# Moving a unit's value products behind the next unit's first transposes on TensorE

## The chip, the cores and the metric

The kernel runs on one core of one Trainium2 chip. Its time is the device time of one execution in microseconds. The profile and the trace come from one further execution, whose instructions were recorded with their start, duration, engine and line. Engines are named as in the profile: PE (TensorE, matmuls and transposes), DVE (VectorE), ACT (ScalarE), POOL (GpSimd), SP (SyncE, which issues DMAs).

## What is computed

An encoder of two layers is run for 1024 prompt frames and 64 sample frames that have 256 cached frames before them. Layer 0 has two mixers side by side, sparse attention (kind "a") and latent attention ("b"); layer 1 has forgetting attention ("c") and stick-breaking attention ("d"). After each pair of mixers come an output projection and a convolutional feed-forward block. Only the part behind the scores matters here:

```python
# a: softmax over the chosen keys, b: softmax with a chunk mask
# c (forgetting)
logits = q @ k.T * HEAD_DIM ** -0.5 + cq - ck        # causal mask
out = softmax(logits) @ v
# d (stick-breaking)
z = q @ k.T * HEAD_DIM ** -0.5                        # strictly causal mask
log_1m = where(mask, log_sigmoid(-z), 0)
after = cumsum(log_1m, reverse=True) - log_1m
out = where(mask, exp(log_sigmoid(z) + after), 0) @ v
```

Each mixer has 8 heads of 64. All is float32.

## The kernel before

All four mixers run through one function, `attention`, each as a stage of its own: latent attention from about 302 us, sparse from 508 us, forgetting from 1692 us, stick-breaking from 2008 us. The work is cut into 36 units. A unit is a pair of heads p (0 to 3) and a tile t of 128 queries (0 to 7) or the 64 sample queries (t = 8). Unit (p, t) has 128(t+1) keys, the sample's has 320. For kinds "b", "c" and "d" the order is pair after pair, t from 0 to 8; for "a" it is `SAMPLE_LAST` (L882): t 0 to 5 of pairs 0 and 1, then 6 and 7 of both, then t 0 to 7 of pairs 2 and 3, then the four sample units.

For each unit PE makes the scores of both heads (`scores`, L1109) in one or two chunks of up to 512 keys, into PSUM banks `S`. Other engines turn them into probabilities in SBUF. PE then transposes these in groups of up to four blocks of 128 keys: `transposed(i, 0)` takes blocks 0 to 3 of both heads, `transposed(i, 1)` blocks 4 to 7 if the unit has them (L1171). The groups go to three PSUM banks `TP` in turn and are copied to SBUF as `pt`, of which there are two sets. `products` (L1181) multiplies `pt` by the values into `O`, which is one PSUM bank, and a copy brings `O` to its place in SBUF (`output`).

Each engine has a program of its own and takes it in order; the programs meet at semaphores. PE's order in round i is written out in the loop at L1209: the first transposes of unit i, the first chunk of scores of a later unit i+ahead, the second transposes of unit i, the second chunk of scores, and then the products of unit i-1. `ahead` is 2 for "a" and "c" and 3 for "b" and "d". Before `products(i)` PE waits for the copies of that unit's transposes and, with `o_out`, until the output copies of all units before it are done:

```python
if i:
    pe.wait_ge(o_out, FROM + i)
for by in ("act", "dve"):
    if groups.copied(i, by):
        pe.wait_ge(copied[by], FROM + groups.copied(i, by))
```

`scores(i, c)` waits until the last use of its bank has been read: by both maxima of that unit on DVE (`max_done`) or, in stick-breaking, by its sigmoids on ACT (`taken_done`).

For "a" and "c" DVE's round i is: its half (head 1) of the copies of both groups of transposes of unit i, a reciprocal for unit i+1 (`over_sum`), the two maxima of unit i+2 (`peak`, L1362, which needs all scores of that unit), then `output(i-1)` (L1410), then a reciprocal for unit i+2. In the sparse stage steps of the key selection stand behind that in some rounds. ACT makes the exponentials and copies head 0; POOL multiplies the exponentials by the reciprocals (L1103), and the transposes wait for this.

For "d" ACT's round i is `output(i-2)` (L1281), the copies of `transposed(i, 0)` for both heads, the sigmoids of the first chunk of unit i+3 (L1270 and L1275), the copies of `transposed(i, 1)`, the sigmoids of the second chunk. DVE makes for each unit two scans and two multiplications (L1394, L1404). Kind "b" also has `expanded`, which for the other kinds does nothing; its output copies stand on ACT.

Of the kernel before, what the change touches and what calls it, by code (L numbers as in the profile page):

```python
# [134 lines left out]
def key_tile(t):  # L135

    return (P * (t + 1), 0) if t < NT else (PAST + DEC, SEQ)
# [732 lines left out]
def queries(t):  # L870
    return DEC if t == NT else P


def blocks(t, g):

    w = key_tile(t)[0]
    return [(b, min(P, w - b * P)) for b in range(4 * g, min(4 * g + 4, (w + P - 1) // P))]
# [9 lines left out]
class Units:  # L887
# [5 lines left out]
    def chunks(self, i):  # L893

        w = key_tile(self.order[i][1])[0]
        return [(0, 0, 512), (1, 512, w - 512)] if w > 512 else [(i % 2, 0, w)]
# [70 lines left out]
def attention(nc, dram, consts, kind, src, home, fetch=None, soon=None):  # L967

    ident, ident_bf = consts["ident"], consts["ident_bf"]
    stick, mla, fox, dsa = kind == "d", kind == "b", kind == "c", kind == "a"  # L970
# [15 lines left out]
    with Phase(nc, f"att_{kind}", "sync") as ph:  # L986
# [75 lines left out]
        def values(p, h, b, r):  # L1062

            if mla:
                return v[p % 2][0:r, b, h * HD:(h + 1) * HD]
            if dsa:
                return src["v"][0:r, b, h * HD:(h + 1) * HD]
            return src["v"][0:r, b, p * P + h * HD:p * P + (h + 1) * HD]
# [37 lines left out]
        def _(pe):  # L1106
# [48 lines left out]
            def piece(i, x, what, a, j):  # L1155
                n = queries(order[i][1])
                tp = TP[x % TPB]
                if x >= TPB:
                    pe.wait_ge(copied[groups.copied_by[x - TPB]], FROM + groups.place[x - TPB])
                if what == "x":  # L1160
                    if j == 0:
                        pe.wait_ge(w_in[a % 2], FROM + 16 * (a // 2 + 1))
                    last = expand(a, j, tp)
                else:
                    pe.wait_ge(prob_ready[a], FROM + i + 1)
                    for b, r in blocks(order[i][1], j):
                        last = tt.transpose(tp[0:r, (b % 4) * P:(b % 4) * P + n],
                                            prob[i % ring][a][0:n, b * P:b * P + r], ident[0:n, 0:n])
                last.then_inc(tp_ready, 1)

            def transposed(i, group):  # L1171
                for x, (what, a, j) in groups.of[i]:
                    if what == "t" and j == group:
                        piece(i, x, what, a, j)

            def expanded(i):
                for x, (what, a, j) in groups.of[i]:
                    if what == "x":
                        piece(i, x, what, a, j)

            def products(i):  # L1181
                p, t = order[i]
                n, s, w = queries(t), i % 2, key_tile(t)[0]
# [5 lines that stand above are left out]
                if mla and t == 0:  # L1189
                    for j in range(6, 9):  # L1190
                        x = groups.jobs[p, j]
                        pe.wait_ge(copied[groups.copied_by[x]], FROM + groups.place[x])
                for g in range(2):
                    for b, r in blocks(t, g):
                        for h in range(2):
                            last = tt.matmul(O[h * HD:(h + 1) * HD, 0:n], values(p, h, b if t < NT else NT + b, r),
                                             pt[s][h][0:r, b, 0:n], start=(b == 0), stop=(b * P + r == w))
                last.then_inc(pv_done, 1)
# [10 lines left out]
            for i in range(n_units):  # L1209
                for c in range(2):  # L1210
                    transposed(i, c)
                    if i + ahead < n_units and c < len(chunks(i + ahead)):
                        scores(i + ahead, c)
                if i:
                    expanded(i)
                    products(i - 1)
            products(n_units - 1)
# [1893 lines left out]
```

## Time and profile before

| | us |
|---|---|
| median of three runs (3003.99 to 3009.82) | 3007.67 |
| the profiled execution | 3008.22 |
| its span in the profile | 3006.4 |
| PE busy in the span | 2833.9 (94%) |
| DVE busy | 2018.3 (67%) |
| ACT busy | 1412.2 (47%) |
| POOL busy | 532.4 (18%) |

The span is the time from the first to the last recorded instruction; the execution's own time is 1.8 us longer. A busy time is that of instructions only: waits are idle time. Starts in a timeline are microseconds from the start of the span. Instructions of the same kind that follow one another are merged into one line of a timeline with their count, and `<-` in square brackets says what ended the idle time before it.

### The profile page before, as it was taken

To read this page: it belongs to the slowest core of one execution; us is meant where nothing else is said; L and a number is where in the kernel's file an instruction comes from. 1 tells how busy PE (TensorE), PEld (TensorE's weight loads), DVE (VectorE), ACT (ScalarE), POOL (GpSimd) and SP (SyncE) were. 2 spreads that over 40 slices of the span, in tenths; PEclk is the share of its full clock that TensorE was granted. 3 is DMA by queue.
4 is the path that set the end of the run, shared out by engine and by line. 5 is a ranking of instruction groups with operands and counts; after the bars stand their busy time and mean duration, and the time that the engine had idled before them with its cause. 6 is when DMAs were issued, how large, how long until landed. Compare 5 with 4: busy or idle time off the path is not lost. (4 is left out here: it accounts for less than half of the span.)

```text
span 3006.4 us, 49479 instructions
## 1 busy us (share of the span) xinstructions
PE 2833.9 (94%) x18462; PEld 2368.9 (79%) x18462; DVE 2018.3 (67%) x3648; ACT 1412.2 (47%) x2850; POOL 532.4 (18%) x410
## 2 busy tenths in 40 slices
PE   8986997999999999899999899999899999999998
PEld 6762564668899999788799566865688999998787
DVE  5447999865867776677631565139857777767777
ACT  5335996552444344433243455348724444444333
POOL 0000222420011110465000231000000111114551
PEclk9996999999999999999999999999999999999999
DMA  4111001021233323654411201120112333326442
GB/s 154 46 36 29 14 14 50 2 65 67 75 97 104 107 97 96 235 172 129 168 51 46 92 2 53 56 77 2 58 74 61 101 109 99 104 91 227 154 130 103
DMA packets 203120, 259.04 MB, mean 86 GB/s; under 512 B 27100, under 2 KB 132180, under 8 KB 202900
## 3 DMA queue, kind: packets, MB, share of 16 engines
q1 hardware_dynamic: 202900, 256.10, 25.8%
q8 instruction: 139, 2.28, 0.3%
q14 instruction: 81, 0.66, 0.1%
HBM read 177.90 MB, written 77.64 MB: 85 GB/s over the span
## 5 line engine op out<-in xcount | busy, mean ns | idle before, releaser
L247 PE MATMUL X<-up_th,high 128*128 128x272 f32 x1232 | 356.4, 289 | 4.1 <-ACT up_U L2287 2.9
L249 PE MATMUL X<-up_th,low_r 128*128 128x272 f32 x1232 | 355.2, 288 | 0.0
L247 PEld LDWEIGHTS X<-up_th,high 128*128 128x128 f32 x1232 | 232.2, 188 | 8.3 <-ACT up_U L2287 6.1
L2248 POOL TENSOR_TENSOR up_sum<-up_U 128x512 f32<-128x512 f32 x20 | 33.4, 1669 | 1131.9 <-DVE up_U L2399 1131.9
L249 PEld LDWEIGHTS X<-up_th,low_r 128*128 128x128 f32 x1232 | 231.9, 188 | 0.0
L2381 DVE SCALAR_TENSOR_TENSOR up_cv<-up_G,tap,up_cv 128x1024 f32<-128x1024 f32 (+1 forms) x176 | 130.3, 782 | 136.9 <-ACT up_cv L2296 135.3
L247 PE MATMUL up_x<-up_th,up_high 128*128 128x272 f32 x704 | 202.9, 288 | 1.4 <-DVE up_low_r L1859 1.4
L249 PE MATMUL up_x<-up_th,up_low_r 128*128 128x272 f32 x704 | 203.7, 289 | 0.0
L248 PE MATMUL X<-sums_r,high 128*128 128x272 f32 x528 | 152.0, 288 | 0.0
L247 PE MATMUL up_y<-up_th,up_high 128*128 128x272 f32 x528 | 151.9, 288 | 0.0
L249 PE MATMUL up_y<-up_th,up_low_r 128*128 128x272 f32 x528 | 151.6, 287 | 0.0
L2795 DVE TENSOR_TENSOR xres<-X,xres 128x1024 f32<-128x1024 f32 x80 | 97.4, 1222 | 72.1 <-PE X L249 72.1
L247 PE MATMUL X<-w_hi_p_r,a_hi_p_r 128*128 128x512 f32 x352 | 137.9, 392 | 0.0
L249 PE MATMUL X<-w_hi_p_r,a_lo_p_r 128*128 128x512 f32 x352 | 137.8, 391 | 0.0
L248 PE MATMUL X<-w_lo_p_r,a_hi_p_r 128*128 128x512 f32 x352 | 137.7, 391 | 0.0
L247 PEld LDWEIGHTS up_x<-up_th,up_high 128*128 128x128 f32 x704 | 132.9, 189 | 1.8 <-DVE up_low_r L1859 1.8
L2692 ACT ACTIVATE w_hi_p_r<-b_f 128x1024 fp32r<-128x1024 f32 x54 | 57.0, 1056 | 161.0 <-POOL b_f L2751 41.9
L249 PEld LDWEIGHTS up_x<-up_th,up_low_r 128*128 128x128 f32 x704 | 132.5, 188 | 0.0
L2770 DVE TENSOR_TENSOR a_lo_p_r<-a_lo_p_f,a_hi_p_r 128x1024 fp32r<-128x1024 f32 x64 | 107.6, 1689 | 10.6 <-ACT a_hi_p_r L2696 10.6
L1859 DVE TENSOR_TENSOR up_low_r<-up_low,up_high 128x1024 fp32r<-128x1024 f32 (+1 forms) x66 | 109.9, 1664 | 1.3 <-ACT up_high L1849 0.6
L1849 ACT ACTIVATE up_high<-up_low 128x1024 fp32r<-128x1024 f32 (+1 forms) x66 | 79.2, 1203 | 64.2 <-DVE up_low L1840 64.2
L2736 POOL TENSOR_TENSOR w_lo_p_r<-b_f,w_hi_p_r 128x1024 fp32r<-128x1024 f32 x38 | 102.2, 2692 | 37.1 <-ACT w_hi_p_r L2692 37.0
(581 smaller groups left out, 8665.6 us busy)
## 6 DMA issues: line engine op xcount, KB each, us to landing
scratch_a<-up_U SPq DMA_DIRECT2D x44, 544.0 KB, 2.7
low<-in_w_up_dram SPq DMA_DIRECT2D x44, 512.0 KB, 5.1
up_low<-in_w_up_dram SPq DMA_DIRECT2D x44, 512.0 KB, 4.9
scratch_s<-up_sum SPq DMA_DIRECT2D x80, 256.0 KB, 2.0
b_f<-in_w_down_dram SPq DMA_DIRECT2D x40, 512.0 KB, 4.4
a_lo_p_f<-scratch_s SPq DMA_DIRECT2D x40, 512.0 KB, 4.2
a_lo_p_f<-scratch_a SPq DMA_DIRECT2D x30, 512.0 KB, 4.5
scratch_att<-out_x SPq DMA_DIRECT2D x16, 512.0 KB, 2.6
```

What stands on the lines that cost most here:

```text
L247: nc.tensor.matmul(out, lh, rh, start=first, stop=False, skip_group_check=on_top)
L248: nc.tensor.matmul(out, lh, rl, start=False, stop=False, skip_group_check=on_top)
L249: return nc.tensor.matmul(out, ll, rh, start=False, stop=last, skip_group_check=on_top)
L1849: nc.scalar.activation(high[:, j0:j1], raw[:, j0:j1], ACT.Copy).then_inc(hi, 1)
L1859: nc.vector.tensor_tensor(low[1][:, j0:j1], low[0][:, j0:j1], high[:, j0:j1].bitcast(F32), ALU.subtract).then_inc(lo, 1)
L2248: g.tensor_tensor(t0, a21, a22, ALU.add).then_inc(pair_summed, 1)
L2381: last = v.scalar_tensor_tensor(cv[:, t0:t0 + n], G[m % 2][:, g0 + j:g0 + j + n], tap[:, j * NF + m:j * NF + m + 1], cv[:, t0:t0 + n], ALU ...
L2692: s_.activation(slots.split(f"w_hi_{what}"), w_source(what), ACT.Copy).then_inc(w_hi, 1)
L2736: g.tensor_tensor(slots.split(f"w_lo_{what}"), w_source(what), slots.high(f"w_hi_{what}"), ALU.subtract).then_inc(w_lo_pool, 1)
L2770: v.tensor_tensor(slots.split(f"{x}_lo_{what}"), of, slots.high(f"{x}_hi_{what}"), ALU.subtract).then_inc(lo, 1)
L2795: v.tensor_tensor(xs, bank[:, 2 * h:2 * h + 2, :], xs, ALU.add).then_inc(added, 1)
```

## The change

In the loop on PE, for "a", "c" and "d", `products(i-1)` is called after `transposed(i, 0)` and ahead of `scores(i+ahead, 0)`, instead of at the end of the round. For "b" the order stays. The programs of the other engines and all semaphores stay as they are.

```diff
             for i in range(n_units):
                 for c in range(2):
                     transposed(i, c)
+                    if c == 0 and i and not mla:
+                        products(i - 1)
                     if i + ahead < n_units and c < len(chunks(i + ahead)):
                         scores(i + ahead, c)
-                if i:
+                if i and mla:
                     expanded(i)
                     products(i - 1)
             products(n_units - 1)
```

## Rows read from the trace of the kernel before

**Rows 1.** The page: its span, and busy time (share) and instructions by engine.
```profile
span 3006.4 us, 49479 instructions
PE 2833.9 (94%) x18462; PEld 2368.9 (79%) x18462; DVE 2018.3 (67%) x3648; ACT 1412.2 (47%) x2850; POOL 532.4 (18%) x410
```

**Rows 2.** Windows (stretch, length, busy by engine, clock): sparse, forgetting, stick-breaking stages.
```profile
509.50:647.00 137.50, 128.25 (x1148) 83.00 (x1148) 108.56 (x349) 79.95 (x201) 59.41 (x72) 0.98 0.11 28
1694.00:1834.00 140.00, 134.37 (x1251) 92.90 (x1252) 92.86 (x308) 79.70 (x201) 51.85 (x72) 0.99 0.11 45
2010.00:2158.00 148.00, 133.21 (x1220) 86.61 (x1219) 132.50 (x144) 128.61 (x357) 0.00 (x0) 0.99 0.07 26
```

**Rows 3.** PE's waits in these stages: waiter, releaser, us in total, times, longest.
```profile
PE att_a_tp L1167 <- POOL att_a_prob L1103: 5.0, 8, 1.5
PE att_a_s L1128 <- DVE att_a_nm L1362: 2.4, 10, 0.3
...
PE att_c_s L1128 <- DVE att_c_nm L1362: 3.3, 14, 0.3
...
PE att_d_s L1128 <- ACT att_d_prob L1275: 8.2, 12, 1.2
```

**Rows 4.** Timeline, forgetting stage: start, duration, engine, line, instruction, tiles, shape, count.
```profile
1751.78 0.79 PE L1135 MATMUL att_c_s<-c_fk,c_fq 64*128 64x512 f32 x2
...
1752.61 1.22 DVE L1362 CUSTOM_DVE_ANT_0 att_c_prob<-att_c_s,att_c_hidden 128x1024 f32<-128x1024 f32 x1 [0.79 <-PE att_c_s L1135]
...
1753.75 1.09 PE L1167 MATMUL att_c_tp<-ident,att_c_prob 128*128 128x128 f32 x8
...
1754.90 0.08 DVE L1362 DVE_READ_ACCUMULATOR2_ANT att_c_nm<- 128x1 f32 x1
1754.90 0.28 DVE L1410 COPY mixed_c<-att_c_o 128x128 f32<-128x128 f32 x1
...
1755.13 0.54 PE L1128 MATMUL att_c_s<-c_kT,c_qT 64*128 64x320 f32 x2 [0.29 <-DVE att_c_nm L1362]
```

**Rows 5.** Groups by shape, forgetting stage, maxima: busy us, mean ns, idle before.
```profile
L1362 DVE CUSTOM_DVE_ANT_0 att_c_prob<-att_c_s,att_c_hidden 128x1024 f32<-128x1024 f32 x8 | 9.5, 1222 | 3.1 <-PE att_c_s L1135 3.1
...
L1362 DVE CUSTOM_DVE_ANT_0 att_c_prob<-att_c_s,att_c_hidden 128x128 f32<-128x128 f32 x8 | 1.9, 276 | 2.4 <-PE att_c_s L1135 2.4
```

**Rows 6.** Groups by shape, same stage: DVE's copies of transposes, POOL's widest multiplication.
```profile
L1250 DVE COPY att_c_pt<-att_c_tp 128x512 f32<-128x512 f32 x24 | 16.6, 691 | 5.7 <-PE att_c_tp L1167 5.7
...
L1103 POOL TENSOR_SCALAR att_c_prob<-att_c_prob,att_c_rr 128x1024 f32<-128x1024 f32 x8 | 9.0, 1120 | 14.4 <-DVE att_c_rr L1385 14.4
...
L1250 DVE COPY att_c_pt<-att_c_tp 128x384 f32<-128x384 f32 x8 | 4.4, 556 | 4.0 <-PE att_c_tp L1167 4.0
```

**Rows 7.** Timeline of PE, stick-breaking stage: products, transposes and scores with their counts.
```profile
2083.68 1.97 PE L1196 MATMUL att_d_o<-att_d_pt,d_v 128*64 128x128 f32 x32
2085.57 0.44 PE L1167 MATMUL att_d_tp<-ident,att_d_prob 128*128 128x128 f32 x2
2085.94 1.13 PE L1128 MATMUL att_d_s<-d_kT,d_qT 64*128 64x512 f32 x4
...
2090.12 0.44 PE L1196 MATMUL att_d_o<-att_d_pt,d_v 128*64 128x128 f32 x4
```

**Rows 8.** Timeline of ACT, stick-breaking stage: output, copies, next sigmoids.
```profile
2064.95 0.66 ACT L1281 ACTIVATE mixed_d<-att_d_o 128x128 f32<-128x128 f32 x1
2065.10 1.48 ACT L1226 ACTIVATE att_d_pt<-att_d_tp 128x512 f32<-128x512 f32 x2
2066.06 1.51 ACT L1270 ACTIVATE att_d_rest<-att_d_s 128x512 f32<-128x512 f32 x2
```

**Rows 9.** ACT's waits, stick-breaking stage: for the products.
```profile
ACT mixed_d L1281 <- PE att_d_o L1196: 6.6, 11, 1.4
```

**Rows 10.** Windows in the latent stage; the number after POOL's is the granted clock.
```profile
385.00:390.00 5.00, 3.23 (x34) 2.67 (x32) 4.81 (x16) 5.00 (x14) 1.77 (x3) 1.00 0.00 2
390.00:395.00 5.00, 4.67 (x36) 4.11 (x36) 4.33 (x14) 4.93 (x12) 2.45 (x3) 0.66 0.00 0
```

## The prediction

> **What bounds the kernel now.** I read the page's busy times first [rows 1]: PE is busy for 94% of a span of 3006.4 us, so what counts is the time in which PE stands still. The edit reaches three stretches only, one for each mixer that isn't latent attention; I cut the windows from the first scores to the last output copy of each [rows 2]. In the sparse stage (137.5 us) and the forgetting stage (140.0 us) PE is busy for 128.3 and 134.4 us and the next engine, DVE, for 108.6 and 92.9 us: PE bounds both, with 9 and 6 us of idle time. The stick-breaking stage (148.0 us) is another case: PE 133.2, DVE 132.5, ACT 128.6 us, three engines equally full, each held up by the others. Then PE's waits [rows 3]: the scores of unit i+2 wait for DVE's maxima 2.4 us in the sparse stage and 3.3 us in the forgetting one, never over 0.3 us at a time, while in stick-breaking they wait 8.2 us for ACT. The latent stage keeps its old order: 0 us.
>
> The timeline of one large forgetting unit shows why those waits are so short [rows 4]. The scores of the 1024-wide unit end at 1752.57. DVE takes its two maxima from 1752.61, then copies the output O of an older unit at 1754.90, done at 1755.18. PE meanwhile has run a unit's products (up to 1753.75) and the next unit's first transposes (1753.75 to 1754.84), and starts the next scores at 1755.13, after a wait of 0.29 us. So the products are the cover under which DVE finds the maxima.
>
> **What the edit removes, adds and moves.** No instruction is added or dropped. products(i-1), 4 to 32 matmul records, goes from the end of PE's round i to the place behind transposed(i, 0); scores(i+ahead, 0), transposed(i, 1) and scores(i+ahead, 1) queue behind it. It brings its own waits along. The copies of unit i-1 it needs are mostly done. The one that matters is o_out: O is a single bank, and products(i-1) may not start until output(i-2) has emptied it. In DVE's program output(i-2) stands in round i-1 behind both maxima of unit i+1, and those need scores(i+1), the last thing PE does in round i-1. So in the new order PE ends scores(i+1), runs transposed(i, 0), and stands still until two maxima and one copy are through. Behind it in PE's queue are the next scores, for which DVE, ACT and POOL all wait. No DMA, SP or POOL issue is moved.
>
> **Forgetting stage.** The gap from the end of scores(i+1) to the start of products(i-1) is, for the 1024-wide unit, 0.04 (scores end to DVE) + 2.57 (1752.61 to 1755.18) + 0.15 (maxima's end to PE's restart in the old order, 1754.98 to 1755.13) = 2.76 us [rows 4]. With a maximum of d us the gap is 2d + 0.32; d runs from 0.276 at 128 keys to 1.222 at 1024 [rows 5], taken as even steps of about 0.135. Gaps for 128, 256, ... 1024: 0.87, 1.14, 1.42, 1.70, 1.96, 2.23, 2.50, 2.76, and 1.28 for the sample's 320. In it PE does the first transposes of unit i: 0.44 us for two records [rows 7], 1.09 for eight [rows 4], so 0.44, 0.66, 0.87 and then 1.09. What is left is the price: for unit i+1 of 256 up to 1024 keys 0.70, 0.76, 0.83, 0.87, 1.14, 1.41, 1.67, together 7.38 us. Two units of a pair cost more, as DVE is late: where a unit's only scores chunk stands ahead of transposed(i-1, 1), the last thing before the gap is those transposes. For the 320-wide unit that is a copy of 0.56, a reciprocal of 0.16 and 0.1 of signalling, then POOL's 1.12 over 1024 keys [rows 6] and half the transposes, 0.55: 2.5 less 1.09 = 1.45. For the 128-wide one, 0.69 [rows 6] + 0.26 + 0.68 (maxima and output) + 0.15, less 0.45 = 1.33. A pair pays 10.16, four pairs 40.6; the first two units have no products to wait for (less 2.0), and the old waits of 3.3 are swallowed: **+35 us**. Without the two late cases it is 27.
>
> **Sparse stage.** Same queues and prices in its own order (0 to 5 twice, 6 and 7 twice, 0 to 7 twice, the four sample units): the 384- to 768-wide units four times 3.60 = 14.4, three of 256 behind late copies 4.65, three of 128 3.9, four each of 896 and 1024 12.3, the sample 4.8: 40 us. Off go 2.4 of old waits and half of the 5.0 in which the transposes wait for POOL [rows 3], since a gap covers them: **+35**, 27 without the late cases. The selection steps that DVE does for the first ten units lie behind output and beside PE's products and scores: nothing, or up to 2 us if that cover is short.
>
> **Stick-breaking stage.** The output copy stands on ACT here, at the head of round i: output(i-2), the copies of transposed(i, 0), then the sigmoids of scores(i+3, 0) [rows 8]. The gain first: ACT's waits for O, 6.6 us [rows 9], go, since products are now done half a round earlier. But the products now wait for output(i-2), which stands behind all sigmoids of unit i+2, and the scores for which ACT waits next stand behind the products. This closes a loop: output, products(i-1), scores(i+3, 0), sigmoids, output. ACT's gap in it is 0.15 of signalling + products (0.44 for 4 records to 1.97 for 32) + scores (1.13 for a 512 chunk of both heads) [rows 7] less the copies, about 1.0 (2065.10 to 2066.06) [rows 8]. For products of 20 records and the 128 to 320-wide scores I take 1.31 and 0.64 to 0.93 by scale. Units 0 to 8 give 1.7, 1.0, 1.05, 1.15, 1.35, 1.4, 1.3, 1.75, 2.55: 13.25 a pair, 53 in all, less 1.7 for the first unit and 5.6 for the last three, which have no scores to delay: 45.7. ACT's old idle time is 148.0 - 128.6 = 19.4 [rows 2], which this replaces: **+26**. The lower end is 0, if DVE, as full as ACT, is the true bound and the gaps fall into time that ACT had anyway; the upper is 35, if the other waits come on top. I take 26, as the loop contains no DVE work.
>
> **The sum.** 35 + 35 + 26 = 96 us on the profiled execution's 3008.2 us (span 3006.4, 1.8 around it; the median of the runs is 3007.67, half a microsecond less): **3104 us**.
>
> **A page against the change.** The granted clock is 0.98 or 0.99 in all three stages [rows 2], so the high one of 1.2 and 2.4 GHz nearly throughout. In the latent stage, PE was busy for 3.23 of 5 us and in the next 5 us the grant was 0.66 [rows 10]. After the edit PE's share in the three stages would be some 75 to 78% (128.3 of 172, 134.4 of 175, 133.2 of 174). The Trainium skill, TensorE: Matmul & The Clock Gate, section "A second HAM failure mode: psum-queue depth-cycling", says that frequent small pauses between groups of matmuls make the clock swing between its two levels, and that throughput then falls through the swings. By that rule the forecast would be too low. The latent stage agrees in that place; whether the shorter pauses here do the same, no row of before shows.
>
> **The rivals.**
> A: products fill the old waits and O is free in time. That decides where the gap 2d + 0.32 is below the 1.09 of the first transposes, so under d = 0.385, or some 230 keys. The 128-wide unit alone is there. If it held everywhere, 2.4 + 3.3 + 8.2 = 13.9 us of waits for the next scores [rows 3] would be filled: 2994, faster. For it: in stick-breaking these waits are real and up to 1.2 us long. Against it: DVE's copy lands at 1755.18, when PE would be ready at 1753.7 [rows 4].
> B: sparse and forgetting pay, stick-breaking doesn't, since DVE bounds it: 3008 + 70 = 3078. For it: DVE's 132.5 of 148; against it: the loop above.
> C: all three pay and the clock falls too. A stretch of 5 us at 0.66 loses 5 x 0.34 = 1.7 us; once a pair in three stages, 12 of them are 20 us: 3124.
> D: the edit changes nothing that lasts (O's release is signalled otherwise than I read): 3008.
>
> **How the numbers follow.** Forecast 3104: 0.62. A 0.06, B 0.15, C 0.14, D 0.03. The range goes from 27 + 27 + 4 = 58 us more (no late copies, stick-breaking nearly free) to C with 14 more for signalling that I priced too short: 3066 to 3138; it leaves out A and D and a little of C. A measurement of this kernel tells apart about 0.2%, 6 us. Faster by more: 0.06; within: 0.03; slower by more: 0.91.
>
> **What would show it.** In the changed profile PE's wait for the output copy (L1196 in the sparse and forgetting stages, for DVE L1410) should come up to some 35 us each, and the waits for the maxima vanish. In stick-breaking ACT's waits for scores should rise and those for O vanish, and PE should wait for ACT's output copy. Stages outside the three should keep their lengths. A forgetting stage below 165 us would refute the price of the gap; a stick-breaking stage of 148 us or less the loop; a grant under 0.95 in a stage would speak for C.

## The result and the profile after

The changed kernel takes 3111.82 us (median of four runs, 3108.07 to 3113.51) against 3008.07 us before: a ratio of 1.0345, with a 95% interval from 1.0327 to 1.0363. The forecast was 3104 us, range 3066 to 3138. The span grew by 105.3 us and PE's busy time by 12.3 us (compare [rows 1]), so some 93 us of the cost are PE standing still. The page of the changed kernel, span and busy times:

```profile
span 3111.7 us, 49479 instructions
PE 2846.2 (91%) x18462; PEld 2370.1 (76%) x18462; DVE 2022.8 (65%) x3648; ACT 1410.2 (45%) x2850; POOL 534.2 (17%) x410
```

The three stages, measured from the first of the matmuls of no use that open a stage on O to the start of its last output copy, in us:

| stage | before | after | difference | forecast |
|---|---|---|---|---|
| sparse | 137.9 | 168.5 | +30.6 | +35 |
| forgetting | 140.9 | 176.9 | +36.0 | +35 |
| stick-breaking | 148.8 | 188.6 | +39.8 | +26 |

The rest of the program kept its length: from the end of the sparse stage to the start of the forgetting one it was 1046.5 us both times, and from the end of the forgetting stage to the start of the stick-breaking one 175.0 and 174.2 us. Windows of the three stages after the change (columns as in [rows 2]); the number after POOL's is the granted clock (the grant), as a share of the high level:

```profile
508.70:676.70 168.00, 130.16 (x1147) 82.19 (x1148) 109.19 (x349) 79.14 (x201) 59.63 (x72) 0.98 0.09 23
1723.70:1900.00 176.30, 136.91 (x1252) 91.79 (x1253) 91.97 (x308) 79.12 (x201) 52.09 (x73) 0.99 0.09 35
2075.00:2263.00 188.00, 145.41 (x1220) 92.65 (x1218) 133.82 (x144) 128.05 (x357) 0.00 (x0) 0.90 0.05 21
```

The clock stayed at its high level nearly throughout in the first two and not in the third, where PE's busy time rose by 12 us for the same instructions. PE's waits in the sparse, forgetting and stick-breaking stages after the change (waiter, releaser, us in total, times, longest):

```profile
PE att_a_o L1196 <- DVE mixed_a L1412: 20.4, 26, 1.3
PE att_a_tp L1167 <- POOL att_a_prob L1103: 16.0, 20, 1.6
...
PE att_c_o L1196 <- DVE mixed_c L1412: 26.6, 27, 1.5
PE att_c_tp L1167 <- POOL att_c_prob L1103: 12.7, 9, 1.6
...
PE att_d_o L1196 <- ACT mixed_d L1283: 36.6, 27, 2.1
PE att_d_tp L1167 <- ACT att_d_pt L1228: 5.1, 10, 0.7
```

The waits of the scores for the maxima [rows 3] are gone from the list, and the products' wait for the output copy, 0.3 to 0.4 us before, leads it in each stage. Beside the waits for the maxima, PE had only these in the forgetting stage before:

```profile
PE att_c_tp L1167 <- POOL att_c_prob L1103: 1.4, 1, 1.4
PE att_c_o L1196 <- DVE mixed_c L1410: 0.4, 1, 0.4
```

The same large forgetting unit as in [rows 4] shows the mechanism: timeline of the changed kernel.

```profile
1795.69 0.80 PE L1135 MATMUL att_c_s<-c_fk,c_fq 64*128 64x512 f32 x2
...
1796.43 1.19 PE L1167 MATMUL att_c_tp<-ident,att_c_prob 128*128 128x128 f32 x8
1796.52 1.23 DVE L1364 CUSTOM_DVE_ANT_0 att_c_prob<-att_c_s,att_c_hidden 128x1024 f32<-128x1024 f32 x1 [0.79 <-PE att_c_s L1135]
...
1798.82 0.08 DVE L1364 DVE_READ_ACCUMULATOR2_ANT att_c_nm<- 128x1 f32 x1
1798.82 0.29 DVE L1412 COPY mixed_c<-att_c_o 128x128 f32<-128x128 f32 x1
...
1799.15 1.53 PE L1196 MATMUL att_c_o<-att_c_pt,c_v 128*64 128x128 f32 x24 [1.53 <-DVE mixed_c L1412]
```

The scores end at 1796.49, the output copy behind the two maxima ends at 1799.11, the products start at 1799.15: a gap of 2.66 us, with 1.53 of it PE's pure wait. Before, products ran in that place.

### The profile page after: what moved, and what is told of

The parts are those of the page before. It is cut to its first block and busy times, and to the rows that moved or that the text cites. A ratio compares the mean times of both kernels' runs of the same rounds, so it can differ in the third digit from the quotient of the medians.

```text
span 3111.7 us, 49479 instructions
## 1 busy us (share of the span) xinstructions
PE 2846.2 (91%) x18462; PEld 2370.1 (76%) x18462; DVE 2022.8 (65%) x3648; ACT 1410.2 (45%) x2850; POOL 534.2 (17%) x410
## 5 line engine op out<-in xcount | busy, mean ns | idle before, releaser
L247 PE MATMUL X<-w_hi_p_r,a_hi_p_r 128*128 128x512 f32 x352 | 137.3, 390 | 0.0
L249 PE MATMUL X<-w_hi_p_r,a_lo_p_r 128*128 128x512 f32 x352 | 137.3, 390 | 0.0
L248 PE MATMUL X<-w_lo_p_r,a_hi_p_r 128*128 128x512 f32 x352 | 137.3, 390 | 0.0
L249 PEld LDWEIGHTS up_x<-up_th,up_low_r 128*128 128x128 f32 x704 | 132.5, 188 | 0.0
L1396 DVE TENSOR_TENSOR_SCAN att_d_left<-att_d_rest 128x128 f32<-128x128 f32 (+8 forms) x72 | 89.5, 1283 | 51.0 <-ACT att_d_rest L1272 51.0
L2738 POOL TENSOR_TENSOR w_lo_p_r<-b_f,w_hi_p_r 128x1024 fp32r<-128x1024 f32 x38 | 104.8, 2761 | 34.2 <-ACT w_hi_p_r L2694 34.0
```

Source lines behind the costliest of these rows:

```text
L247: nc.tensor.matmul(out, lh, rh, start=first, stop=False, skip_group_check=on_top)
L248: nc.tensor.matmul(out, lh, rl, start=False, stop=False, skip_group_check=on_top)
L249: return nc.tensor.matmul(out, ll, rh, start=False, stop=last, skip_group_check=on_top)
L1396: v_.tensor_tensor_scan(left[i % 2][h][0:n, SEQ - w:SEQ][:, ::-1], r, r, 1.0, ALU.mult, ALU.bypass).then_inc(scan_done[h], 1)
L2738: g.tensor_tensor(slots.split(f"w_lo_{what}"), w_source(what), slots.high(f"w_hi_{what}"), ALU.subtract).then_inc(w_lo_pool, 1)
```

## The experiments

Theory Q is the prediction's: the products wait for an output copy that stands behind maxima or sigmoids. Its rivals: S, the products simply delay the next scores by their own length; C, the clock. Differences below are to the runs of before on the same chip; stages as in the table above.

**Moving the output copy ahead, PE's new order kept.** The edit on DVE and ACT:

```diff
 # DVE, round i
                 for c in range(2):
                     pieces_of(dve, "dve", i, "t", c)
+                    if i and c == 0 and not mla:
+                        output(i - 1)
...
-                    if not mla:
-                        output(i - 1)
...
 # ACT, round i, stick-breaking
-                    if i >= 2:
-                        output(i - 2)
                     for c in range(2):
                         pieces_of(act, "act", i, "t", c)
+                        if i and c == 0:
+                            output(i - 1)
...
-                for i in (n_units - 2, n_units - 1):
-                    output(i)
+                output(n_units - 1)
```

> PE's order is that of the changed kernel; only the output copies are moved ahead in their queues, to the place behind the copies of the unit's first transposes: output(i-1) before the maxima of unit i+2 on DVE, before the sigmoids of unit i+3 on ACT. Theory Q (the products wait for an output copy that stands behind maxima or sigmoids): the 105 us are gone, 2995 to 3020 us, and PE's waits for the output copies fall from 20 to 37 us a stage to under 5. Theory S (the products, some 42 us a stage, delay the next scores wherever the output copy stands): still above 3080 us. Theory C (PE's pauses lower the clock and that is most of the cost): between the two, with the stick-breaking stage still below a grant of 0.95.

Measured: 3041.98 us, ratio 1.0116 (1.0099 to 1.0133); stages 153.1, 153.2 and 154.3, so +15.2, +12.3 and +5.5. That lies between Q and S, where C had put its time. But C's condition failed: the stick-breaking stage ran at a grant of 1.00 (window of that stage):

```profile
2038.40:2192.00 153.60, 131.45 (x1221) 85.46 (x1218) 132.53 (x144) 128.01 (x357) 0.00 (x0) 1.00 0.07 25
```

The wait for the output copy fell to 0.3 to 0.4 us a stage, as Q says, and with it 68 of 104 us. The 5.5 us left in the stick-breaking stage go with ACT's waits for O, 15.2 us against 6.6 before. In the first two stages another wait came up. PE's waits, sparse and forgetting:

```profile
PE att_a_tp L1167 <- POOL att_a_prob L1103: 21.8, 32, 1.6
...
PE att_c_tp L1167 <- POOL att_c_prob L1103: 14.0, 14, 1.6
```

They were 5.0 [rows 3] and 1.4 us before. The rise, 16.8 and 12.6, is the stages' +15.2 and +12.3 within 2 us. The timeline shows the chain: DVE's reciprocal, the first of POOL's two multiplications, then PE's transposes of the unit's second head, which had waited 1.59 us:

```profile
1778.33 0.15 DVE L1386 RECIPROCAL att_c_rr<-att_c_rs 128x1 f32<-128x1 f32 x1
...
1778.58 1.79 POOL L1103 TENSOR_SCALAR att_c_prob<-att_c_prob,att_c_rr 128x1024 f32<-128x1024 f32 x2 [1.11 <-DVE att_c_rr L1386]
...
1779.85 0.63 PE L1167 MATMUL att_c_tp<-ident,att_c_prob 128*128 128x128 f32 x4 [1.59 <-POOL att_c_prob L1103]
```

So products(i-1), at the end of the round, had been cover for two chains: the maxima ahead of the next scores, and the reciprocal with POOL's multiplication ahead of the next transposes. I had seen the second only in two units of a pair. Theory P, formed here: what is left in these two stages is that lost cover.

**Two stages alone, one stage alone.**

```diff
-                    if c == 0 and i and not mla:
+                    if c == 0 and i and kind in "ac":      # only_ac; "d" for only_d
                         products(i - 1)
...
                 if i and mla:
                     expanded(i)
+                if i and kind not in "ac":                 # "d" for only_d
                     products(i - 1)
```

> New order in the sparse and forgetting stages alone, stick-breaking as before. Theory Q by the stages of the changed kernel: 30 + 36 us more, 3074 us. A rival in which the stages share their cost (the sparse stage's delay met by something later) would give another sum, below 3060 us.

> New order in the stick-breaking stage alone. By the stage's length in the changed kernel 40 us more, 3048 us. By the prediction's loop alone (26 us, no loss of clock) 3034 us; a grant of about 0.90 in the stage and 3048 us say that the clock has a part in it.

Measured: 3073.83 us (ratio 1.0223, 1.0206 to 1.0240) and 3045.24 us (1.0126, 1.0109 to 1.0143), 67.5 and 39.0 us more. Together that is 106.5, against 103.8 for the whole change: the stages add up to within 3 us, and nothing later gives time back. The stick-breaking stage had a grant of 0.90 again, which leaves the loop and the clock to be told apart.

**Filling PE's pause in stick-breaking.** `spin` issues four matmuls of no use; they go to a transpose bank whose copies are done by then.

```diff
                     if c == 0 and i and kind in "d":
+                        if kind == "d" and order[i][1] not in (5, 6, 7):       # fill_d; (5, 6, 7, 8) for fill_d_short
+                            pe.wait_ge(copied["act"], FROM + groups.copied(i - 1, "act"))
+                            spin(nc, TP[(groups.of[i][0][0] + 2) % TPB][:], consts, 4)
                         products(i - 1)
```

> As only_d, with four 128x512 bf16 matmuls of no use put into PE's pause ahead of the products, into the transpose bank that comes next, for the units of tiles 0 to 4 and 8, where the pause is longest (some 0.9 us of work at the high clock in a pause of 1.3 to 2.1 us). If the lost clock has a part of the stage's 40 us, the grant goes back to 0.97 or more and the time falls to 3034 to 3040 us. If the clock costs nothing, the time stays at 3048 us or rises by the filling.

> As fill_d, without the filling in the sample units, where it stood ahead of the products with no pause left (scores came 0.8 us later there, four times 0.8 = 3 us). If the lost clock has a part in the stage's 40 us beside the loop, the stage is 181 us with a grant of 0.97 or more, so 7 us for the clock and 32 for the loop; without a part 185 us or more.

Measured with the first: 3044.62 us (1.0127, 1.0111 to 1.0144), no faster than without filling, though the grant was 0.98 and the stage shorter, 184.1 for 187.8 us. The reason stands in the sample unit. PE's timeline there without filling, then with it:

```profile
2049.83 0.39 PE L1167 MATMUL att_d_tp<-ident,att_d_prob 64*128 64x64 f32 x3 [0.53 <-ACT att_d_pt L1229]
2050.49 1.97 PE L1196 MATMUL att_d_o<-att_d_pt,d_v 128*64 128x128 f32 x32 [0.27 <-ACT mixed_d L1284]
```

```profile
2051.61 0.39 PE L1167 MATMUL att_d_tp<-ident,att_d_prob 64*128 64x64 f32 x3 [0.53 <-ACT att_d_pt L1232]
2052.10 1.04 PE L264 MATMUL att_d_tp<-ident_bf 128*128 128x512 bf16 x4
2053.07 1.97 PE L1196 MATMUL att_d_o<-att_d_pt,d_v 128*64 128x128 f32 x32
```

The pause there is 0.27 us only, so the filling pushes the products back: 1.46 us after the transposes' start instead of 0.66. Without the filling in those units: 3036.12 us (1.0101, 1.0086 to 1.0117), stage 177.8 us. The windows of that stage, first without filling, then with the shorter one:

```profile
2008.60:2195.70 187.10, 145.01 (x1221) 92.11 (x1218) 133.88 (x144) 127.89 (x357) 0.00 (x0) 0.90 0.06 21
```

```profile
2007.50:2185.00 177.50, 145.44 (x1298) 91.78 (x1299) 133.86 (x144) 128.25 (x357) 0.00 (x0) 1.00 0.06 22
```

At a grant of 1.00 the stage is 29.0 us longer than before and 10.0 us shorter than at 0.90: 29 for the loop, 10 for the clock. I had expected 7 for the clock and 32 for the loop, so the split is 3 us off. The filling itself hardly delays the products: PE's wait for the output copy is still there in as many places as in the changed kernel (27), and in 18 of the 19 filled rounds PE waited another 0.75 to 1.25 us behind the filling. PE's wait with the shorter filling:

```profile
PE att_d_o L1196 <- ACT mixed_d L1287: 26.2, 27, 1.6
```

The filled kernel stays slower than before; it only measures.

**Moving the reciprocal too.** For sparse and forgetting; the output copy as in early_out, stick-breaking in the old order.

```diff
                 for c in range(2):
                     pieces_of(dve, "dve", i, "t", c)
+                    if c == 0 and i + 1 < n_units and not mla:
+                        over_sum(i + 1, 1)
...
-                if i + 1 < n_units:
+                if i + 1 < n_units and mla:
                     over_sum(i + 1, 1)
```

> New order in the sparse and forgetting stages, stick-breaking as before. On DVE the output copy stands ahead of the maxima as in early_out, and the reciprocal of the next unit's second head too is moved up, behind the copy of the unit's first transposes, so that POOL can multiply a group of scores earlier. Theory P (what was left of the cost in early_out, 15 + 12 us in these stages, is the lost cover for the reciprocal and POOL's multiplication, for which the transposes then waited 21.8 and 14.0 us): these waits fall under 6 us a stage, the stages return to 137 to 142 us each, 2998 to 3010 us. Theory S (the rest is the delay of the scores behind the products): the waits for POOL turn into others and the time stays above 3028 us.

Measured: 3020.65 us (1.0043, 1.0029 to 1.0057); stages 145.0 and 144.5, +7.1 and +3.6, in the profiled execution, which at 3016.13 us was the fastest of five. Neither theory's bounds hold it. The waits for POOL fell, but not under 6 us (sparse, forgetting):

```profile
PE att_a_tp L1167 <- POOL att_a_prob L1103: 12.6, 23, 1.5
...
PE att_c_tp L1167 <- POOL att_c_prob L1103: 6.3, 9, 1.4
```

They are 7.6 and 4.9 us above before, again the stages' surplus to within 1.5 us. The move took only a part of the chain away.

> As only_ac, with the reciprocal moved up but the output copy left behind the maxima. If the two costs lie one behind the other, 27 us less than only_ac: 3046 us. If POOL's chain runs beside the wait for the output copy for the most part, 3055 to 3072 us, with the wait for the output copy up to 30 us or more in each stage.

With the reciprocal moved and the output copy left behind the maxima: 3056.83 us (1.0166, 1.0148 to 1.0183); stages 162.4 and 169.4, 6.7 and 8.8 shorter than in only_ac. The time is in the range for a chain that runs beside the wait for the output copy for the most part, but near its lower end. PE's waits for POOL shrank by 21.9 us in the two stages and those for the output copy grew by 14.3 (from 20.7 and 26.6 us in only_ac):

```profile
PE att_a_o L1196 <- DVE mixed_a L1413: 28.9, 32, 1.6
PE att_a_tp L1167 <- POOL att_a_prob L1103: 4.9, 10, 1.4
...
PE att_c_o L1196 <- DVE mixed_c L1413: 32.7, 35, 1.6
PE att_c_tp L1167 <- POOL att_c_prob L1103: 1.7, 2, 1.4
```

So about two thirds of POOL's chain were hidden behind the other wait. The net of 7.6 us is only half of the 15.5 us by which the stages shrank; PE's busy time was some 6 us less as well, at a grant of 1.00 in both stages, where only_ac had 0.98. Whether the moved reciprocal has a part in that is not shown.

> PE's order of before in all stages, the reciprocal moved up as in ac_out_sum. Its gain where the products still cover POOL: at most the 5.0 and 1.4 us in which the transposes waited for POOL before, 3000 to 3007 us. A larger gain would say that ac_out_sum's time owes something to the moved reciprocal alone and not to the order.

3004.74 us against 3006.57, ratio 0.9991 (0.9982 to 1.0000); stages 137.3 and 139.3, 0.6 and 1.6 us shorter. It can't be told from no change: no gain from the reciprocal's place is seen as long as the products cover it.

**Shortening POOL's work.** ac_out_sum with:

```diff
-                    pr = prob[i % ring][h][0:n, 0:w]
+                    pr = prob[i % ring][h][0:n, 0:w if mla else min(w, P)]
```

> As ac_out_sum, but POOL multiplies only the first 128 keys of each unit in the sparse and forgetting stages (the other keys' probabilities stay without their division by the sum), 0.37 us in place of up to 1.12. Theory P: what is left of the cost in ac_out_sum (7 and 4 us) is the transposes' wait for POOL (12.6 and 6.3 us); these waits fall under 4 us each and the stages to 134 to 140 us, 2995 to 3008 us in all. If the rest has another cause (scores that come later behind the products), the stages stay at 143 us or more and the time above 3014 us.

Measured: 3009.42 us (1.0004, 0.9994 to 1.0014); stages 141.4 and 139.8. PE's waits for POOL, sparse and forgetting:

```profile
PE att_a_tp L1167 <- POOL att_a_prob L1103: 7.6, 14, 1.4
...
PE att_c_tp L1167 <- POOL att_c_prob L1103: 3.0, 9, 1.4
```

The whole is 1.4 us above P's range. The forgetting stage is 1.1 us under its old length: P holds there. The sparse stage is between the bounds of P and of its rival; it still has 3.5 us more than before and 2.6 us more of waits for POOL than before. With so little of POOL's work left, its multiplication alone can't be what is late. The trace names one link ahead of it: DVE's reciprocals waited for ACT's exponentials 13.6 us there (40 times), against 3.7 us (11 times) before. No run took this link, or the selection steps on DVE, away, so the cause of the rest is open. A kernel faster than before was not found.

## Why the prediction was right, and where its sizes were off

**The mechanism.** The step that carried the forecast, O's release behind the maxima, is shown twice: by the gap of 2.66 us in the large unit, for which the prediction had 2.76, and by early_out, in which the output copy alone was moved and 68 us went away. That the time of the three stages adds up, and that nothing else moved, is shown by only_ac and only_d.

**Forgetting: +35 forecast, +36.0 measured.** PE's waits went from 5.1 us (3.3 for the maxima, 1.4 for POOL, 0.4 for the output copy) to 39.3, a rise of 34.2. The two late units of a pair cost what they were priced at, 2.83 us a pair for 2.78:

```profile
1804.40 0.63 PE L1167 MATMUL att_c_tp<-ident,att_c_prob 128*128 128x128 f32 x4 [1.59 <-POOL att_c_prob L1103]
...
1809.77 0.36 PE L1167 MATMUL att_c_tp<-ident,att_c_prob 64*128 64x64 f32 x3 [1.24 <-POOL att_c_prob L1103]
```

The first is the case as told, POOL's multiplication ahead of the transposes. In the second I had the products wait for DVE's late output copy; PE waited for POOL instead, so its size came right by luck. The sentence that the wait for the output copy alone should come to some 35 us in each stage was wrong: 26.6 here and 20.4 in the sparse stage. Two slips in the working change nothing: 2.5 less 1.09 is 1.41, not 1.45, and the three shares of PE after the edit are 75 to 77%.

**Sparse: +35 forecast, +30.6 measured.** Here the mis-sized term is the price of the gaps, 40 us. PE's waits went from 8.3 us (with the small ones) to 36.8; the rise of 28.5 and 1.9 us more of busy time are the stage's growth to within 0.2. Most of the old waits for POOL that I had taken off by half are still there: the first unit's was 1.40 us before and is 1.41 after, and by the two timelines some 4 of the 5.0 us stayed. So the new waits are some 32 us: 20.4 for the output copy, where the 384- to 1024-wide units were priced at 26.7, and some 12 for POOL, where the other units were priced at 13.4. In a 1024-wide unit:

```profile
611.94 1.13 PE L1128 MATMUL att_a_s<-kaT,qaT 64*128 64x512 f32 x4
613.00 1.43 PE L1167 MATMUL att_a_tp<-ident,att_a_prob 128*128 128x128 f32 x8
...
615.74 1.53 PE L1196 MATMUL att_a_o<-att_a_pt,va 128*64 128x128 f32 x24 [1.31 <-DVE mixed_a L1412]
```

The gap from 613.07 to 615.74, 2.67 us, is near the 2.76 of the prediction, but the transposes in it took 1.43 us instead of 1.09, so 1.31 us were left to wait instead of 1.67.

**Stick-breaking: +26 forecast, +39.8 measured.** The loop (output, products, scores, sigmoids) is what happened. ACT's waits before, beside the 6.6 us for the products [rows 9], then all of them in the changed kernel:

```profile
ACT att_d_rest L1270 <- PE att_d_s L1139: 5.0, 10, 0.9
ACT att_d_pt L1226 <- PE att_d_tp L1167: 4.0, 11, 0.5
ACT att_d_rest L1270 <- DVE att_d_left L1394: 1.9, 3, 0.8
ACT att_d_rest L1270 <- PE att_d_s L1128: 1.7, 3, 0.6
```

```profile
ACT att_d_rest L1272 <- PE att_d_s L1139: 29.6, 17, 2.7
ACT att_d_rest L1272 <- PE att_d_s L1128: 25.5, 15, 2.9
ACT att_d_pt L1228 <- PE att_d_tp L1167: 2.8, 2, 1.5
ACT mixed_d L1283 <- PE att_d_o L1196: 2.4, 2, 1.5
```

The total of 60.3 us is 41.1 more than the 19.2 before, the stage's surplus to within 1.3. The gain that I had counted against it came for the most part: the waits for O went from 6.6 to 2.4 us. At the high clock (the filled kernel) the loop cost 29.0 us for the 26 forecast. The term that was missing is the clock, which the forecast set at nothing in all stages and rival C at 20 us in three: it fell in one, for 10 us. What that is for a single instruction group shows in the scores of one 512 chunk, 1.13 us in [rows 7]; changed kernel, PE:

```profile
2144.62 1.80 PE L1196 MATMUL att_d_o<-att_d_pt,d_v 128*64 128x128 f32 x16 [2.11 <-ACT mixed_d L1283]
2146.34 2.06 PE L1128 MATMUL att_d_s<-d_kT,d_qT 64*128 64x512 f32 x4
```

They followed a pause of 2.11 us. The same products in only_d followed a pause of 2.12 us and took 1.09 us, the time of the high clock, so the length of that one pause does not decide it. Of the 12.2 us by which PE's busy time rose in the stage some 10 were paid. That these are the scores and products of the loop, and the rest transposes ahead of a wait, is argued and not shown.

**The rivals.** A (O free in time) fell with the wait lists, and even where O was made free, in early_out, the old waits weren't filled: another one stood behind. B (stick-breaking free of cost) fell: DVE, 132.5 of 148 us busy before, was 133.8 of 188 after. C came true in one stage of three. D fell.

**The sum.** 35 + 35 + 26 = 96 forecast, 30.6 + 36.0 + 39.8 = 106.4 measured: one term 4 too large, one 1 and one 14 too small, of which 10 are the clock and 3 the loop. The first and the last error have opposite signs, so in the total they cancel in part.

## What to carry to other kernels

Before moving work forward in an in-order queue, list the waits that it brings along and ask where in the other engine's queue their release stands: here one 0.29 us copy behind two maxima made PE wait up to 1.5 us a unit. Ask as well what the moved work was covering in its old place; there were two chains under these products, and freeing the first only bared the second. And price the clock for each stage by itself: here one stage lost it and two with as many waits of PE did not, and the runs do not say why.

## What the runs showed of the hardware

The granted clock fell in one stage only. In the sparse and forgetting stages PE waited 46 and 36 times for the output copy or POOL, up to 1.6 us each time, and the grant stayed at 0.98 and 0.99; in the stick-breaking stage it waited 27 times for the output copy, up to 2.1 us each time, and the grant went to 0.90. The Trainium skill, TensorE: Matmul & The Clock Gate, section "A second HAM failure mode: psum-queue depth-cycling", says of another kernel that frequent short pauses between groups of matmuls made the clock swing between its two levels; the stick-breaking stage agrees (0.90, 10 us), the other two don't, so pauses of this kind alone were not enough here. Four matmuls of no use in a pause, 1.03 to 1.04 us of work, brought the grant back to 1.00, and the stage became 10 us shorter; where the pause was 0.27 us only, they delayed the products by 0.8 us.
